# Gathering the first expert's rows tile by tile, with GpSimd making a middle part

## The chip, the cores and the metric

The kernel runs on one core of a Trainium2 chip. The metric is the time of one execution on the device, in microseconds (us), the median of several runs. Engines are named as in the profile: PE is TensorE's matmul (PEld its weight load), DVE is VectorE, ACT is ScalarE, POOL is GpSimd, SP is SyncE, which here only issues DMAs.

## The reference, cut to what matters

One decoder block over 256 tokens of width 1024: attention and convolution mixers, then a mixture of 32 experts with the top 4 chosen for each token, then a gated embedding and a final norm. The part that the change touches is the entry to the experts:

```
h = h + merged @ w_o                       # mixers done
xt = rmsnorm(h, norm_ffn)                  # 256 x 1024
logits = xt @ w_router + b_router          # 256 x 32
top_val, top_idx = top_k(logits, 4)
# tokens are sorted by expert; each expert takes its rows:
#   g = x_e @ w_gate[e] + b_gate[e];  u = x_e @ w_up[e] + b_up[e]
#   out += gate * ((clip(u) + 1) * swish(min(g, 7))) @ w_down[e] + b_down[e]
```

All 32 experts' matrices, 12 MB each in float32, are read from memory once.

## The kernel before, in words

The 256 tokens are two tiles of 128 (t = 0, 1). Every engine has its own hand-ordered instruction list; they meet at semaphores. SP's DMA order is hand-written too: expert weights come in 2 MB chunks, six per expert, into a ring of six places, and the chunk of the next expert is issued when PE has used the place (`chunk_used`, L333). Ahead of that loop SP issues a few "kept" pieces of later experts (L588), each when its place is free, the last of them when both tiles' parts are ready (`parts_ready`).

Each tile of normalised rows is written as three bf16 parts, so that a selection product of bf16 parts keeps float32 accuracy. The high part is made by ACT (`bf16_part(t, 0)`, L1196), the remainder of it by DVE in one instruction (`middle_part(t)`, L1608), the middle part by ACT from this (`bf16_part(t, 1)`, L1193), and the low part by DVE (`last_part(t)`, L1614).

Routing on DVE is a chain of small instructions on 128 x 32 values: `top(t)` (L1564 to L1569) and `choose(t)` (L1572 to L1579), which ends in `routed`, a 0/1 matrix. PE multiplies it by a triangular matrix (L919 to L923, into bank 2), which counts for each token its rank within each expert; DVE turns that into `ranks` (L1636, L1638), and `dve_select` (L425, L428) compares the ranks of expert 0 with slot numbers, which gives the 0/1 selection `sel`. PE gathers expert 0's rows with it: `gather_first` (L945) multiplies 6 pieces (2 tiles, 3 parts) by the selection, 8 matmuls for a piece. DVE then scales the result into `xT` (`dve_take`, L435), and PE starts on expert 0's gate weights (`pe_expand`, L374).

The order around the change, before: PE does the second tile's transposes and logits, 8 matmuls that compute nothing (`pe_stay_warm`, L417), the ranks of both tiles, 6 more such matmuls, then all 48 gather matmuls. DVE does `top(1)`, `choose(1)`, `middle_part(1)`, the ranks of both tiles, the selection of both tiles, `last_part(1)`. POOL does nothing here but a power of -0.5 for each tile's mean square (L639, `power_rows(1)`), and waits for the next norm.

Of the kernel before, what the change touches and what calls it, by code (L numbers as in the profile page):

```python
# [19 lines left out]
ALU = mybir.AluOpType  # L20
# [3 lines left out]
P = 128  # L24
# [7 lines left out]
def build_block(nc, x, p, norm_mix, w_in, b_forget, w_attn_out, conv_w, conv_b, conv_ln_g, conv_ln_b,  # L32
# [39 lines left out]
    with ExitStack() as ctx:  # L72
# [204 lines left out]
        def tap(j, m):  # L277
# [26 lines left out]
            conv_turned ln_step ln_pow ln_ready ln_back silu_arg silu_ready gates_sig  # L304
            branch_a branch_c merge_step merge_sum merged_high merged wo_high wo_low wo_done h_mid first_rows half_mean
            pple_turned pT_ready proj_done ple_ready part_step part_a 
            logits_done routed_ready gates3_ready route_step rank_done ranks_ready route_exp gatesT_done gatesT_ready flag_ready
            bias_part bias_ready parts_ready
            sel_ready gathered xT_ready gslot_ready selT_ready gclip_ready gsig_ready gglu uclip h_ready
            turned hT_ready y_ready combined chunk_used  # L310
# [100 lines left out]
            pe_combine_tile(pe, i, b, 0, first)  # L411
            pe_combine_tile(pe, i, b, 1, first).then_inc(s["combined"], 1)

        def pe_stay_warm(times):

            for _ in range(times):
                nc.tensor.matmul(bank_x[:, :], ident_b[:], ident_b[:].unsqueeze(1).broadcast_to([P, 4, P]),  # L417
                                 start=True, stop=True)

        def dve_select(dve, i, e, b, chunk, back):  # L420
# [198 lines left out]
        @block.gpsimd  # L619
        def _(pool):  # L620
            n = [0]

            def const(ins):
                n[0] += 1
                ins.then_inc(s["consts"], 1)
                pool.wait_ge(s["consts"], n[0])

            def masked(t, op, fill, base, pattern, mult):
                const(nc.gpsimd.affine_select(out=t, in_=t, compare_op=op, fill=fill, base=base, pattern=pattern,
                                              channel_multiplier=mult))  # L630

            const(nc.gpsimd.memset(mhalf[:], -0.5))
            for t in (ident, ident_b):
                const(nc.gpsimd.memset(t[:], 0.0))
                masked(t[:], ALU.not_equal, 1.0, 0, [[-1, P]], 1)

            def power(ready, count, out, in_, done):
                pool.wait_ge(s[ready], count)
                nc.gpsimd.tensor_tensor(out, in_, mhalf[:, 0:out.shape[1]], ALU.pow).then_inc(s[done], 1)  # L639

            def power_rows(norm):
                for t in range(NT):
# [12 lines left out]
            const(nc.gpsimd.memset(before_b[:], 1.0))  # L655
            masked(before_b[:], ALU.is_gt, 0.0, 0, [[1, P]], -1)
            const(nc.gpsimd.iota(slot_id[:].rearrange("p c a s -> p (c a s)"),
                                 pattern=[[SLOTS, CHUNKS], [0, 2], [1, SLOTS]], base=0, channel_multiplier=0,
                                 allow_small_or_imprecise_dtypes=True))
            const(nc.gpsimd.memset(expert_hot[:], 0.0))  # L660
            for part in range(3):
                masked(expert_hot[:], ALU.not_equal, 1.0, -part * E, [[-1, E]], 1)
            const(nc.gpsimd.memset(reg_f[:, 0:512], 0.0))
            assert n[0] == N_CONST, n[0]

            power("ln_step", 4, stat[:, 28:30], stat[:, 26:28], "ln_pow")
            power_rows(1)
            power_rows(2)
            power_rows(3)

# [2 lines left out]
        def _(pe):  # L673
# [185 lines left out]
            def turn_rows(t, half, ready, count, group=GROUP):  # L859

                pe.wait_ge(s[ready], count)
                for c in range(4):
                    k = half * 4 + c
                    last = nc.tensor.transpose(bank[4 + 2 * t + half][:, c * P:(c + 1) * P],
                                               h[:, t, features(k, group)], ident[:])
                last.then_inc(s["x_turned"], 1)
# [42 lines left out]
            for n in range(2):  # L909
                out_product(1, KD - 2, n)  # L910
                out_product(1, KD - 1, n).then_inc(s["wo_done"], 1)
            turn_rows(1, 0, "h_mid", 3)
            turn_rows(1, 1, "h_mid", 4)
            route_logits(1, 0)
            route_logits(1, 1)
            pe_stay_warm(8)

            pe.wait_ge(s["routed_ready"], 2)
            nc.tensor.matmul(bank[2][:, 0:E], before_b[:], routed[:, 0, :], start=True, stop=True)  # L919
            nc.tensor.matmul(bank[2][:, E:2 * E], ones_b[:], routed[:, 0, :], start=True, stop=False)  # L920
            nc.tensor.matmul(bank[2][:, E:2 * E], before_b[:], routed[:, 1, :], start=False, stop=True)
            for t in range(NT):
                last = nc.tensor.matmul(bank[2][0:1, 2 * E:3 * E], ones_b[:, 0:1], routed[:, t, :], start=t == 0,  # L923
                                        stop=t == NT - 1)
            last.then_inc(s["rank_done"], 1)
            pe_stay_warm(6)


            def gather(i, e, b):
                pe_gather(pe, i, b)  # L930
                pe_gather_gates(i, e, b)

            def gather_first():

                nc.tensor.matmul(bank_x[:, :], ident_b[:], slot_id[:, 0, 0, 0:1].broadcast_to([P, HALF]),
                                 start=True, stop=True)
                pe.wait_ge(s["sel_ready"], 1)
                order = [(0, 0), (0, 1), (0, 2), (1, 0), (1, 1), (1, 2)]
                for t, part in order:
                    if part == 2 or t == 0:  # L940
                        pe.wait_ge(s["parts_ready"], t + 1)
                    else:
                        pe.wait_ge(s["part_a"], 2 * t + part + 1)
                    for k in range(KD):
                        last = nc.tensor.matmul(bank_x[:, k * SLOTS:(k + 1) * SLOTS], x_parts[:, t, part, features(k)],  # L945
                                                sel[:, 0, t, 0, :], start=False, stop=True,
                                                skip_group_check=True)
                last.then_inc(s["first_rows"], 1)

            def first_pass():  # L950
                gather_first()
                pe.wait_ge(s["bias_ready"], 1)
                pe_expand(pe, 0, 0, 0)
                pe.wait_ge(s["gates3_ready"], 1)
                pe_gather_gates(0, 0, 0)
                for t in range(NT):
                    last = nc.tensor.transpose(bank[3][0:E, t * P:(t + 1) * P], gate_w[:, t, :], ident[:])
                last.then_inc(s["gatesT_done"], 1)
                pe_expand(pe, 0, 0, 1)
                pe.wait_ge(s["gslot_ready"], 1)  # L960
                gather(1, 1, 1)
                pe_turn(pe, 0)
                pe_down(pe, 0, 2)
                pe.wait_ge(s["gatesT_ready"], 1)
                pe.wait_ge(s["flag_ready"], 1)
                pe_expand(pe, 1, 1, 0)
                pe_expand(pe, 1, 1, 1)
                pe_combine(pe, 0, 0, True)
                gather(2, 2, 0)
                pe_turn(pe, 1)  # L970
                pe_down(pe, 1, 3)
                one(2, 2, 0)
# [351 lines left out]
        def _(dve):  # L1324
# [231 lines left out]
            def route(ins):  # L1556
                link(ins, "route_step", rstep)
# [54 lines left out]
            def last_part(t):  # L1612
# [15 lines left out]
            nc.vector.tensor_scalar(stat[:, 3:4], stat[:, 9:10], 1.0 / D, stat[:, 10:11], ALU.mult,  # L1628
                                    ALU.add).then_inc(s["mean_sq"], 1)
            take_turned(3, g_ffn, 8, hnT_ffn)  # L1630
            top(1)
            choose(1)
            middle_part(1)

            dve.wait_ge(s["rank_done"], 1)
            route(nc.vector.scalar_tensor_tensor(out=ranks[:], in0=bank[2][:, 0:NT * E].rearrange("p (t e) -> p t e", t=NT),  # L1636
                                                 scalar=1.0, in1=routed[:], op0=ALU.add, op1=ALU.mult))
            nc.vector.tensor_scalar(ranks[:], ranks[:], -1.0, None, ALU.add).then_inc(s["ranks_ready"], 1)  # L1638
            dve.wait_ge(s["ranks_ready"], 1)

            def first():
                dve_select(dve, 0, 0, 0, 0, 2)
                last_part(1)
                dve_take(dve, 0, 0, "first_rows")
                weigh(0)
# [116 lines left out]
```

## Time and profile before

| | |
|---|---|
| median of 3 runs | 1152.45 us (1152.35 to 1152.79) |
| the profiled execution | 1152.39 us, span 1150.6 us |
| PE busy | 1067.8 us, 93% |
| DVE, ACT, POOL busy | 316.6, 192.2, 12.1 us |
| memory read | 438.17 MB, 382 GB/s over the span |
| the chain that ended last | PE 51%, DMA 44% |

Times within the span are counted from its start. A row's "idle before" is time in which the engine waited ahead of the instruction, with what ended it.

### The profile page before, as it was taken

What the parts mean: (1) busy time and instruction counts of PE and PEld (TensorE: products, weight loads), DVE (VectorE), ACT (ScalarE), POOL (GpSimd) and SP (SyncE); (2) the same over time, 40 slices, a digit from 0 to 9 for tenths busy, and PEclk for the clock granted to TensorE, in tenths of its full rate; (3) what the DMA queues carried; (4) which work ended last, traced back from release to release, by engine and by line L of the source; (5) the groups of instructions that cost most, each with busy time, mean ns of one, the idle gap of its engine ahead of it and who ended that gap; (6) DMA issues with size and microseconds to landing.
All of it is one profiled execution on the core that took longest, in us unless ns stands there. A gap on an engine that the chain in (4) does not pass through costs nothing.

```text
span 1150.6 us, 15944 instructions
## 1 busy us (share of the span) xinstructions
PE 1067.8 (93%) x6773; PEld 513.5 (45%) x6774; DVE 316.6 (28%) x610; ACT 192.2 (17%) x356; POOL 12.1 (1%) x35
## 2 busy tenths in 40 slices
PE   8999999999989988888999999998988888889887
PEld 6999887333333333333333333333333333333336
DVE  5989597211111111111111111111111111111137
ACT  5554243101000000000001111100000000000024
POOL 2000000000000000000000000000000000000000
PEclk9999999999999999999999999999999999999999
DMA  9845576999999999999999999999999999999980
GB/s 298 260 147 220 194 298 253 396 427 427 428 428 428 428 429 428 428 428 428 428 428 428 426 427 427 427 426 428 427 427 428 428 428 428 428 427 428 429 359 37
DMA packets 52835, 439.93 MB, mean 382 GB/s; under 512 B 5019, under 2 KB 23987, under 8 KB 27572
## 3 DMA queue, kind: packets, MB, share of 16 engines
q1 hardware_dynamic: 52500, 438.19, 91.7%
q10 hardware_dynamic: 288, 1.05, 0.2%
q8 instruction: 38, 0.62, 0.2%
q14 instruction: 9, 0.07, 0.0%
HBM read 438.17 MB, written 1.05 MB: 382 GB/s over the span
## 4 chain that ended last, share of the span: by engine, by line
PE 51%; DMA 44%; issue 2%; DVE 1%; ACT 1%; POOL 0%; POOLq 0%; DVEq 0%
DMA ring_low<-in_w_up 42%; PE bank L374 21%; PE bank L730 9%; PE bank L395 7%; PE bank L828 2%; DMA ring_low<-in_w_ple_gate 2%; PE bank L405 2%; PE bank L341 2%; PE bank L854 2%; PE bank L1033 1%; PE bank L891 1%; ACT wide L463 1%; PE bank L382 1%; PE bank L360 1%; PE bank L758 0%
## 5 line engine op out<-in xcount | busy, mean ns | idle before, releaser
L374 PE MATMUL bank<-ring_low,wide 128*64 128x512 f32 x2000 | 450.8, 597 | 46.3 <-DMA ring_low<-in_w_up 42.6
L374 PEld LDWEIGHTS bank<-ring_low,wide 128*64 128x64 f32 x2000 | 138.3, 137 | 337.3 <-issue 239.8
L395 PE MATMUL bank<-ring_high,wide 128*64 128x512 f32 x1024 | 226.8, 595 | 21.3 <-ACT wide L463 21.3
L440 DVE TENSOR_SCALAR wide<-bank 128x512 f32<-128x512 f32 x32 | 22.1, 691 | 458.8 <-PE bank L374 458.8
L395 PEld LDWEIGHTS bank<-ring_high,wide 128*64 128x64 f32 x1024 | 70.7, 137 | 155.9 <-issue 127.6
L730 PE MATMUL bank<-x_parts_r,w_parts_r 128*128 128x256 f32 x480 | 87.8, 285 | 0.0
L444 DVE TENSOR_SCALAR wide<-bank 128x512 f32<-128x512 f32 x32 | 22.1, 691 | 220.7 <-PE bank L374 220.7
L730 PEld LDWEIGHTS bank<-x_parts_r,w_parts_r 128*128 128x128 f32 x480 | 74.7, 192 | 1.5 <-issue 1.5
L457 ACT ACTIVATE wide<-bank 128x256 f32<-128x256 bf16 x32 | 12.2, 382 | 348.7 <-PE bank L351 348.7
L730 PE MATMUL bank<-x_parts_r,ring_parts 128*128 128x256 f32 x240 | 67.8, 283 | 0.0
L405 PE MATMUL bank<-wide 64*128 64x512 f32 x256 | 63.9, 616 | 0.2 <-ACT wide L468 0.2
L341 PEld LDWEIGHTS bank<-sel,wide 128*128 128x128 bf16 x1488 | 52.0, 118 | 23.6 <-issue 23.6
L453 ACT ACTIVATE wide<-wide 128x512 f32<-128x512 f32 x32 | 20.2, 630 | 241.5 <-DVE wide L440 241.5
L468 ACT ACTIVATE wide<-bank,gate_slot 128x512 f32<-128x512 f32 x32 | 22.0, 686 | 222.8 <-PE bank L395 222.8
L341 PE MATMUL bank<-sel,wide 128*128 128x64 bf16 x1488 | 55.3, 198 | 0.0
L1385 DVE SCALAR_TENSOR_TENSOR reg_d<-reg_d,params 128x256 f32<-128x256 f32 x120 | 48.8, 477 | 0.0
L730 PEld LDWEIGHTS bank<-x_parts_r,ring_parts 128*128 128x128 f32 x240 | 46.0, 192 | 0.0
L435 DVE TENSOR_TENSOR wide<-bank,params 128x512 f32<-128x512 f32 x32 | 22.1, 691 | 75.6 <-PE bank L351 75.1
L130 DVE TENSOR_TENSOR ring_parts<-ring_low,w_parts_r 128x2048 fp32r<-128x2048 f32 x17 | 38.9, 2286 | 5.4 <-ACT w_parts_r L1086 5.4
L405 PEld LDWEIGHTS bank<-wide 64*128 64x128 f32 x256 | 21.9, 186 | 40.6 <-issue 39.8
L1086 ACT ACTIVATE w_parts_r<-ring_low 128x2048 fp32r<-128x2048 f32 x17 | 32.4, 1907 | 4.9 <-DMA ring_low<-in_w_in 4.9
L442 DVE TENSOR_TENSOR wide<-wide 128x512 f32<-128x512 f32 x32 | 22.1, 692 | 22.3 <-ACT wide L453 22.3
(254 smaller groups left out, 692.8 us busy)
## 6 DMA issues: line engine op xcount, KB each, us to landing
ring_high<-in_w_down SPq DMA_DIRECT2D x64, 2048.0 KB, 21.8
ring_low<-in_w_up SPq DMA_DIRECT2D x64, 2048.0 KB, 25.6
ring_low<-in_w_gate SPq DMA_DIRECT2D x61, 2048.0 KB, 24.4
ring_low<-in_w_in SPq DMA_DIRECT2D x18, 1024.0 KB, 8.8
wide<-in_w_o SPq DMA_DIRECT2D x2, 2048.0 KB, 10.6
ring_low<-in_w_ple_gate SPq DMA_DIRECT2D x4, 1024.0 KB, 24.3
ring_low<-in_w_attn_out SPq DMA_DIRECT2D x1, 2048.0 KB, 7.7
ring_low<-in_w_conv_out SPq DMA_DIRECT2D x1, 2048.0 KB, 8.2
```

Of the source, the lines that this page charges most:

```text
L130: nc.vector.tensor_tensor(ring_parts[:, n % FRONT, :], ring_low[:, n % FRONT, :], w_parts_r[:, n % 4, :], ALU.subtract).then_inc(s["w_low" ...
L341: last = nc.tensor.matmul(bank_x[:, k * SLOTS:(k + 1) * SLOTS], x_parts[:, t, part, features(k)], sel[:, b, t, 0, :], start=n == 0, stop=n ...
L374: last = nc.tensor.matmul(dst[n * 64:(n + 1) * 64, :], xT[:, GROUP * c + kk, :], at[:, col + n * HALF:col + (n + 1) * HALF], start=False, ...
L395: last = nc.tensor.matmul(bank_y[n * 64:(n + 1) * 64, :], hT[:, k % 4, (k // 4) * 64:(k // 4 + 1) * 64], ring_slot(slot)[:, kk * D + n * H ...
L405: last = nc.tensor.matmul(acc_bank[t][n][:, :], selT[n * 64:(n + 1) * 64, b, t * P:(t + 1) * P], y_sb[n * 64:(n + 1) * 64, :], start=first ...
L435: nc.vector.tensor_tensor(xT, bank_x[:, :].rearrange("p (k s) -> p k s", k=KD), bcast(g_ffn, SLOTS), ALU.mult).then_inc(s["xT_ready"], 1)
L440: nc.vector.tensor_scalar(g_clip, bank_g[:, :], SWIGLU_LIMIT, None, ALU.min).then_inc(s["gclip_ready"], 1)
L730: last = nc.tensor.matmul(dst[:, j * BLK:(j + 1) * BLK], a, b, start=k == 0 and q == 0, stop=k == KD - 1 and q == len(products) - 1)
L828: last = nc.tensor.matmul(bank[first_bank + m // 2][:, (m % 2) * T:(m % 2 + 1) * T], out_mat(mat)[:, k, m * P:(m + 1) * P], rows[:, k, :], ...
L854: last = nc.tensor.matmul(bank[4 + 2 * t + n][:, :], merged_parts[mp][:, k, t * P:(t + 1) * P], w_o_part(wp, k)[:, n * HALF:(n + 1) * HALF ...
L1086: nc.scalar.activation(w_parts_r[:, n % 4, :], ring_low[:, n % FRONT, :], ACT.Copy).then_inc(s["w_high"], 1)
L1385: ins = nc.vector.scalar_tensor_tensor(out=conv[:, m, :], in0=z_pad[:, m, j:j + T], scalar=tap(j, m), in1=conv[:, m, :], op0=ALU.mult, op1 ...
```

## The change

POOL takes over the second tile's middle part, as two instructions (a product and a subtraction) in place of DVE's one. The first tile's ranks, its selection and its 24 gather matmuls are put ahead of the second tile's routing; the second tile's rank and selection follow on their own. PE's matmuls that compute nothing go from 8 and 6 to 5 and 2, and write to another bank.

```diff
         # gpsimd, behind power_rows(1)
+            pool.wait_ge(s["rstd"], 2 * NT)
+            nc.gpsimd.tensor_tensor(rows_ffn[1], h[:, 1, :], stat[:, 5:6].broadcast_to([P, D]),
+                                    ALU.mult).then_inc(s["rows_scaled"], 1)
+            pool.wait_ge(s["rows_scaled"], 1)
+            pool.wait_ge(s["part_a"], 3)
+            nc.gpsimd.tensor_tensor(rows_ffn[1], rows_ffn[1], x_parts[:, 1, 0, :],
+                                    ALU.subtract).then_inc(s["part_step"], 1)
         # tensor
             turn_rows(1, 0, "h_mid", 3)
+            pe.wait_ge(s["routed_ready"], 1)
+            nc.tensor.matmul(bank[2][:, 0:E], before_b[:], routed[:, 0, :], start=True,
+                             stop=True).then_inc(s["rank_first"], 1)
             turn_rows(1, 1, "h_mid", 4)
             route_logits(1, 0)
             route_logits(1, 1)
-            pe_stay_warm(8)
+            nc.tensor.matmul(bank_x[:, :], ident_b[:], slot_id[...], start=True, stop=True)
+            pe.wait_ge(s["sel_first"], 1)
+            gather_first(0)
+            pe_stay_warm(5, bank_g)
             pe.wait_ge(s["routed_ready"], 2)
-            nc.tensor.matmul(bank[2][:, 0:E], before_b[:], routed[:, 0, :], start=True, stop=True)
             ...
             last.then_inc(s["rank_done"], 1)
-            pe_stay_warm(6)
+            pe_stay_warm(2, bank_g)
             def first_pass():
-                gather_first()
+                pe.wait_ge(s["sel_ready"], 1)
+                gather_first(1).then_inc(s["first_rows"], 1)
         # vector
             take_turned(3, g_ffn, 8, hnT_ffn)
+            def rank_rows(t):
+                route(nc.vector.scalar_tensor_tensor(out=ranks[:, t, :], in0=bank[2][:, t * E:(t + 1) * E], scalar=1.0,
+                                                     in1=routed[:, t, :], op0=ALU.add, op1=ALU.mult))
+                nc.vector.tensor_scalar(ranks[:, t, :], ranks[:, t, :], -1.0, None,
+                                        ALU.add).then_inc(s["ranks_ready"], 1)
+                dve.wait_ge(s["ranks_ready"], t + 1)
+            def select_rows(t):
+                return nc.vector.tensor_scalar(sel[:, 0, t]..., slot_id[:, 0]..., ranks[:, t, 0:1], None, ALU.is_equal)
+            dve.wait_ge(s["rank_first"], 1)
+            rank_rows(0)
+            select_rows(0).then_inc(s["sel_first"], 1)
+            nc.vector.tensor_scalar(hot[:, 0, :], expert_hot[...], 1.0, None, ALU.mult)
             top(1)
             choose(1)
-            middle_part(1)
             dve.wait_ge(s["rank_done"], 1)
-            route(... ranks of both tiles ...)
+            rank_rows(1)
             def first():
-                dve_select(dve, 0, 0, 0, 0, 2)
+                select_rows(1).then_inc(s["sel_ready"], 1)
                 last_part(1)
                 dve_take(dve, 0, 0, "first_rows")
```

## Rows read from the trace of the kernel before

**Rows 1.** The page: DMA over the span in 40 slices, the chain by line.

```profile
DMA  9845576999999999999999999999999999999980
DMA ring_low<-in_w_up 42%; PE bank L374 21%; PE bank L730 9%; PE bank L395 7%; PE bank L828 2%; DMA ring_low<-in_w_ple_gate 2%; PE bank L405 2%; PE bank L341 2%; PE bank L854 2%; PE bank L1033 1%; PE bank L891 1%; ACT wide L463 1%; PE bank 
```

**Rows 2.** Stretches: span, PE, PEld, DVE, ACT, POOL busy, clock, DMA share, GB/s.

```profile
204.00:206.00 2.00, 2.00 (x12) 0.72 (x10) 0.00 (x0) 0.00 (x0) 0.00 (x0) 1.00 0.69 164
210.00:300.00 90.00, 87.25 (x586) 34.91 (x584) 14.18 (x30) 8.49 (x22) 0.00 (x0) 1.00 1.01 428
```

**Rows 3.** Timeline of SP's DMA issues, 198 to 208 us: start, duration of the issue.

```profile
198.86 0.33 SPq L588 DMA_DIRECT2D reg_b<-in_w_gate  x1
203.98 3.76 SPq L333 DMA_DIRECT2D ring_low<-in_w_gate  x2
```

**Rows 4.** Timeline, 191 to 199 us: start, duration, engine, line, idle before.

```profile
191.17 0.68 DVE L1340 TENSOR_TENSOR reg_b<-bank,params 128x512 f32<-128x512 f32 x1
191.33 0.54 POOL L639 TENSOR_TENSOR stat<-stat,mhalf 128x1 f32<-128x1 f32 x1 [10.02 <-DVE stat L1628]
191.90 1.15 ACT L1196 ACTIVATE wide<-h,stat 128x1024 bf16<-128x1024 f32 x1 [0.97 <-POOL stat L639]
192.87 1.89 PE L417 MATMUL bank<-ident_b 128*128 128x512 bf16 x8
193.12 0.25 DVE L1564 SCALAR_TENSOR_TENSOR reg_f<-bank,stat,b_router_sb 128x32 f32<-128x32 f32 x1 [1.28 <-issue]
193.64 0.24 DVE L1567 TENSOR_SCALAR reg_f<-reg_f,top 128x32 f32<-128x32 f32 x1
194.96 0.19 DVE L1576 TENSOR_TENSOR routed<-reg_f 128x32 bf16<-128x32 f32 x1
195.21 1.27 DVE L1608 SCALAR_TENSOR_TENSOR reg_b<-h,stat,wide 128x1024 f32<-128x1024 f32 x1
195.38 0.20 PE L923 MATMUL bank<-routed,ones_b 128*1 128x32 bf16 x2
196.41 0.21 DVE L1636 SCALAR_TENSOR_TENSOR ranks<-bank,routed 128x64 f32<-128x64 f32 x1
196.52 1.06 ACT L1193 ACTIVATE wide<-reg_b 128x1024 bf16<-128x1024 f32 x1 [3.47 <-DVE reg_b L1608]
196.88 0.19 DVE L425 TENSOR_SCALAR hot<-expert_hot 96x64 bf16<-96x64 f32 x1
197.00 0.41 DVE L428 TENSOR_SCALAR sel<-slot_id,ranks 128x128 bf16<-128x128 bf16 x2
197.46 1.89 PE L945 MATMUL bank<-sel,wide 128*128 128x64 bf16 x48 [0.48 <-DVE sel L428]
197.61 1.22 DVE L1614 TENSOR_TENSOR wide<-reg_b,wide 128x1024 bf16<-128x1024 f32 x1 [0.21 <-ACT wide L1193]
```

**Rows 5.** POOL's groups, 0 to 16 us: line, names, shapes, count, busy, mean ns.

```profile
L629 POOL TENSOR_SCALAR_AFFINE_SELECT head_hot<-head_hot 128x8 bf16<-128x8 bf16 x3 | 0.6, 192 | 0.4
L629 POOL TENSOR_SCALAR_AFFINE_SELECT ident<-ident 128x128 f32<-128x128 f32 x1 | 0.3, 292 | 0.2 <-POOL ident L634 0.2
```

**Rows 6.** Timeline, 7.8 to 15 us, DVE beside POOL.

```profile
7.88 0.75 DVE L1332 TENSOR_SCALAR reg_e<-h,stat 128x1024 f32<-128x1024 f32 x1 [0.67 <-POOL stat L639]
8.05 0.71 POOL L647 MEMSET ones_r<- 1x128 f32 x1
13.01 1.23 DVE L1364 TENSOR_TENSOR x_parts_r<-hnT,x_parts_r 128x1024 fp32r<-128x1024 f32 x1
13.30 1.00 POOL L629 TENSOR_SCALAR_AFFINE_SELECT expert_hot<-expert_hot 96x32 f32<-96x32 f32 x1
14.45 0.21 POOL L629 TENSOR_SCALAR_AFFINE_SELECT expert_hot<-expert_hot 96x32 f32<-96x32 f32 x1
```

**Rows 7.** Around 1030 us: PE's timeline, and one stretch with its clock.

```profile
1030.19 0.41 PE L360 MATMUL bank<-reg_a,hot 96*64 96x512 bf16 x2 [2.80 <-issue]
1031.00:1032.00 1.00, 1.00 (x6) 0.50 1.07 459
```

More of the change, by code:

```diff
@@ L306, in build_block @@
             pple_turned pT_ready proj_done ple_ready part_step part_a
-            logits_done routed_ready gates3_ready route_step rank_done ranks_ready route_exp gatesT_done gatesT_ready flag_ready
+            logits_done rows_scaled rank_first sel_first routed_ready gates3_ready route_step rank_done ranks_ready route_exp gatesT_done gatesT_ready flag_ready
             bias_part bias_ready parts_ready
@@ L412, in pe_combine, with pe_stay_warm @@
             pe_combine_tile(pe, i, b, 1, first).then_inc(s["combined"], 1)
-        def pe_stay_warm(times):
+        def pe_stay_warm(times, where=bank_x):
             for _ in range(times):
-                nc.tensor.matmul(bank_x[:, :], ident_b[:], ident_b[:].unsqueeze(1).broadcast_to([P, 4, P]),
+                nc.tensor.matmul(where[:, :], ident_b[:], ident_b[:].unsqueeze(1).broadcast_to([P, 4, P]),
                                  start=True, stop=True)
@@ L915, in _, with gather_first @@
             route_logits(1, 1)
-            pe_stay_warm(8)
-            pe.wait_ge(s["routed_ready"], 2)
-            nc.tensor.matmul(bank[2][:, 0:E], before_b[:], routed[:, 0, :], start=True, stop=True)
[L920 to L925, printed above, removed]
-            pe_stay_warm(6)
[L929 to L939, printed above, removed]
+            def gather_first(t):
+                for part in range(3):
                     if part == 2 or t == 0:
@@ L947, in gather_first, with gather @@
                                                 skip_group_check=True)
-                last.then_inc(s["first_rows"], 1)
+                return last
+            nc.tensor.matmul(bank_x[:, :], ident_b[:], slot_id[:, 0, 0, 0:1].broadcast_to([P, HALF]),
+                             start=True, stop=True)
+            pe.wait_ge(s["sel_first"], 1)
+            gather_first(0)
+            pe_stay_warm(5, bank_g)
+            pe.wait_ge(s["routed_ready"], 2)
+            nc.tensor.matmul(bank[2][:, E:2 * E], ones_b[:], routed[:, 0, :], start=True, stop=False)
+            nc.tensor.matmul(bank[2][:, E:2 * E], before_b[:], routed[:, 1, :], start=False, stop=True)
+            for t in range(NT):
+                last = nc.tensor.matmul(bank[2][0:1, 2 * E:3 * E], ones_b[:, 0:1], routed[:, t, :], start=t == 0,
+                                        stop=t == NT - 1)
+            last.then_inc(s["rank_done"], 1)
+            pe_stay_warm(2, bank_g)
+            def gather(i, e, b):
+                pe_gather(pe, i, b)
+                pe_gather_gates(i, e, b)
             def first_pass():
-                gather_first()
+                pe.wait_ge(s["sel_ready"], 1)
+                gather_first(1).then_inc(s["first_rows"], 1)
                 pe.wait_ge(s["bias_ready"], 1)
@@ L1630, in _ @@
             take_turned(3, g_ffn, 8, hnT_ffn)
+            def rank_rows(t):
[5 more added lines that the diff above has]
+            def select_rows(t):
+                return nc.vector.tensor_scalar(sel[:, 0, t].rearrange("p a s -> p (a s)"),
+                                               slot_id[:, 0].rearrange("p a s -> p (a s)"), ranks[:, t, 0:1], None,
+                                               ALU.is_equal)
+            dve.wait_ge(s["rank_first"], 1)
+            rank_rows(0)
+            select_rows(0).then_inc(s["sel_first"], 1)
+            nc.vector.tensor_scalar(hot[:, 0, :], expert_hot[:, 0:1].broadcast_to([3 * E, SLOTS]), 1.0, None, ALU.mult)
             top(1)
             choose(1)
-            middle_part(1)
             dve.wait_ge(s["rank_done"], 1)
[L1636 to L1639, printed above, removed]
+            rank_rows(1)
             def first():
-                dve_select(dve, 0, 0, 0, 0, 2)
+                select_rows(1).then_inc(s["sel_ready"], 1)
                 last_part(1)
```

## The prediction

> **What bounds the kernel now.** I read the page first. DMA is nine tenths busy or more from the eighth slice on, almost to the end, and the longest entry of the chain is a weight transfer, 42% [rows 1]. The stretches agree: from 210 us DMA moves 428 GB/s without a pause [rows 2]. An expert's six chunks take longer to move than to use, so from there on the end is fixed by when this stream starts. The last hole in it is seen at 204 to 206 us, 164 GB/s [rows 2]: SP issues the first ring chunk of the loop at 203.98, when PE has used the first gate chunk [rows 3], and what was issued before (the kept piece at 198.86 is the last large one) is by then nearly through. So every microsecond by which PE starts expert 0 earlier or later is a microsecond at the end, as long as the hole is there. Of the hole this row shows (1 - 164 / 428) x 2 = 1.2 us, and it has edges beside; its size caps a gain, and a loss has no cap.
>
> What sets expert 0's start is read from the timeline [rows 4]. Two arms meet. The selection: `routed` for tile 1 ends at 195.15, PE's ranks at 195.58, but DVE is in the middle part (195.21 to 196.48) and takes the ranks only at 196.41; both selections end at 197.41, the 48 gather matmuls run from 197.46 to 199.35. The parts: middle part to 196.48, ACT 196.52 to 197.58, low part 197.61 to 198.83, and the last 8 matmuls after it. 40 of the 48 at an average of 1.89 / 48 = 0.04 us take to about 199.0, the low part ends at 198.83: the arms are level, and shortening one alone gives nothing.
>
> **The change on the selection arm, if nothing collides.** Tile 0's ranks (196.88 - 196.41 = 0.47 for the two instructions with gaps), selection (half of 0.41) and `hot` (0.19), about 0.9 us, go into DVE's idle 1.28 us ahead of 193.12, behind the take that ends at 191.85 [rows 4]. They cost nothing there, 0.4 us is spare. PE's early rank matmul and the zeroing matmul (0.2 us each) stand before and behind the logits and hold up nobody on a path. Then 24 gather matmuls (0.95 us) and 5 empty ones (5 x 1.89 / 8 = 1.2 us) end at about 195.3, as `routed` comes (195.15). Behind it: ranks at PE 0.45, DVE 0.45 without waiting for the middle part, one selection 0.2: ready at 196.4 in place of 197.4. Then 24 matmuls in place of 48: the arm ends at 197.45, 1.9 us earlier. Dropping empty matmuls (8 to 5, 6 to 2) costs nothing here but activity of PE (last rival).
>
> **The parts arm.** It now hangs on two POOL instructions of 128 x 1024 with two inputs. POOL's gap between dependent instructions is 14.45 - (13.30 + 1.00) = 0.15 us [rows 6], so the product starts at 191.87 + 0.15 = 192.02; the high part that the subtraction wants is there at 193.05 [rows 4] and does not bind. Before has no large POOL arithmetic, so I bound t, the time of one. One input and one output cost (292 - 192) / 120 = 0.83 ns per element above about 0.19 us [rows 5]; 1024 elements are 1.04 us if the second input is free (lower end; DVE needs 1.22 to 1.27 for it [rows 4]), 1.89 if the inputs come one after the other, 2.74 if the output does too (upper end). I take 2.3, the middle of the last two, since a second input is unlikely to be free on an engine that is not faster than DVE with one.
>
> By the Trainium skill (GPSIMD Engine Reference, section Elementwise — side-by-side cycle accounting) a two-input float32 instruction of 2048 elements takes 4497 ns; scaled to 1024, an estimate of some 2.25 us.
>
> If POOL only had to be waited for, the subtraction would end at 192.02 + 2.3 + 0.15 + 2.3 = 196.77, against 196.48 for DVE's single instruction: 0.3 us late, and the arm carries that through unchanged (ACT 1.06, low part 1.22, 8 matmuls).
>
> **The collision.** DVE and POOL hold each other up. A POOL select of 96 x 32 takes 0.21 us alone (14.45), but 1.00 us when it starts at 13.30 under a DVE instruction with two inputs in SBUF, and it ends at 14.30, 0.06 after that one (13.01 + 1.23) [rows 6]. A memset of one partition took 0.71 us under DVE's one-input 128 x 1024 instruction and ended 0.13 after it, 8.76 against 8.63; that form runs 1024 elements in 0.75 us where two inputs need 1.23, so it is in a faster mode that uses more ports [rows 6]. The late one waits for the whole of the early one. No row shows DVE waiting for POOL, as every POOL instruction so far is short. I take it to be the same both ways: whichever is in, the other waits to its end.
>
> The Trainium skill says so (SBUF — State Buffer, section Who interferes with whom): the shared pair of ports is an exclusive lock, taken by a DVE instruction in a two-port mode or with two SBUF inputs, and "the other fully blocks". The rows agree for POOL behind DVE: 1.00 us in place of 0.21.
>
> Which DVE instructions are hit: the "-1" on the ranks, the selections, `hot`, the two comparisons, the scan and the two instructions behind it, the subtraction for the exponent. Free are those that read PSUM (L1564, L1636), the maximum and the sum. With t = 2.3:
>
> - 191.85 to 192.10 rank product (PSUM, free). 192.02 to 194.32 POOL's product. The "-1" waits and ends at 194.40 (0.08 behind POOL, of the 0.06 and 0.13 read above). DVE's selection of tile 0 could begin at 194.43, POOL's subtraction at 194.47: a race.
> - POOL in front: subtraction to 196.77, selection to 196.85, `hot` to 197.0, routing of tile 1 195.15 - 193.12 = 2.03, to 199.05; ranks at PE 0.5 (195.15 to 195.58, and a gap), ranks on DVE 0.47, selection 0.23, to 200.25; the low part stands behind this selection on DVE, 1.22, to 201.48. Before: 198.83. 2.65 us later.
> - DVE in front: selection and `hot` to 194.85, subtraction about 194.9 to 197.2; the first two routing instructions run, the comparison waits to 197.28; from the end of the first comparison to `routed` took 1.27 (193.88 to 195.15), to 198.55; then 0.5 + 0.47 + 0.23 + 1.22, to 200.96. 2.15 us later.
>
> The middle is 2.4 us. By then ACT's middle part (197 to 198.3) is long done: the bound has moved from the parts to DVE's order, in which the low part comes last. Nothing else covers it: SP's kept piece waits for the same low part and is 2.4 us later, the first ring chunk is issued at 203.98 + 2.4 = 206.4, the hole in the DMA stream grows by as much, and the whole stream behind it follows. Sum: 1152.39 + 2.4 = 1154.8 for an execution like the profiled one; this lies 0.06 under the median of 1152.45, so 1154.8 stands for the median too. With t from 1.89 to 2.74 both holds change, -0.8 to +0.9: 1153.8 to 1156.0 over both races.
>
> **Rivals.**
>
> *POOL gives way, DVE does not wait.* Then the rows above are all there is: DVE keeps its times, POOL's instructions are held for 0.1 to 0.5 us by the small ones. The parts arm is 0.3 to 0.8 us late, the selection arm early and idle: 1152.7 to 1153.2, no measurable change. For it: only this direction is in the rows. Against: waiting for the whole instruction looks like a lock.
>
> *POOL is quick.* With t of 1.04 and no waiting of DVE the subtraction ends at 194.3, the selection arm binds, 1.9 us earlier: 1150.5, which is the most the change can give. With the lock, t of 1.04 makes 1152.3 to 1153. Against: nothing makes the second input free.
>
> *The clock falls.* Once in the steady part PE stood idle for 2.80 us ahead of 1030.19, and its granted clock was then 0.50, 1.2 GHz in place of 2.4 [rows 7]. If POOL wins the race, PE has nothing from about 193.1 (192.87 and the zeroing matmul) to the first selection at 196.85, 3.7 us, and less filling afterwards. At half clock the 24 + 5 matmuls take 2.1 us more and stand ahead of the ranks, of which 1 to 1.5 us shows, and some of the first gate chunk 1 us more: 1156.3 to 1158. It decides only where PE's idle time passes about what the row shows.
>
> The full 1.9 us also needs the hole to be that long; if the 1.2 us of the one row are all of it, the most is 1151.2. This belongs to the same case.
>
> **How the numbers follow.** Waiting both ways, clock kept: 0.56, 1154.8 with 1153.8 to 1156.0. POOL gives way: 0.22. Clock falls as well: 0.14. POOL quick: 0.06. The rest, 0.02, anything. The range 1152.4 to 1157.2 leaves out the quick case and the far end of the clock case. What can be told from no change is about 0.2%, 2.3 us, so the line is at 1154.75: half of the likeliest case lies above it (0.28), with all of the clock case (0.14): slower 0.43. Faster needs more than the 1.9 us that the arms can give: 0.03. Same 0.54.
>
> **What would show it.** DVE's "-1" on tile 0's ranks or its first selection, 0.2 us long before, at 1 to 2.4 us and ending with a POOL product; POOL's two instructions at 1.9 to 2.7 us; tile 1's low part behind the selection and ending near 201.2; first ring chunk issued near 206.4; DMA as before from there. I am wrong if DVE's small instructions keep their 0.2 us beside POOL, if a POOL instruction is under 1.5 us, or if the first ring issue moves and the end does not.

## The result and the profile after

The changed kernel takes 1155.43 us (median of 8 runs, 1153.89 to 1155.98) against 1152.28 us for the kernel before (8 runs, 1150.6 to 1152.79). The ratio is 1.0028 with a 95% interval of 1.0019 to 1.0037: slower, by 3.2 us. The runs of either kernel scatter by 2 us, partly ahead of the change: in the profiles below, GpSimd's power instruction (L639), with which the changed stretch begins, starts anywhere from 189.6 to 191.6 us. So two intervals carry the argument: from the start of this power instruction to SP's first issue of a ring chunk (L333), called the first interval, and from there to the end of the span.

| kernel | power starts | first ring issue | interval | span | from the issue to the end |
|---|---|---|---|---|---|
| before | 191.33 | 203.98 | 12.65 | 1150.6 | 946.6 |
| after | 191.34 | 206.97 | 15.63 | 1153.9 | 946.9 |

Of the 3.3 us by which the span is longer, 2.98 stand in the first interval, and the second, 0.3 longer, carries them to the end. DMA's row of the page (40 slices of the span) and its share in stretches (span, PE, PEld, DVE, ACT, POOL busy, clock, DMA share, GB/s) say the same for the kernel after:

```profile
DMA  9845576999999999999999999999999999999980
206.00:208.00 2.00, 2.00 (x12) 0.68 (x10) 0.74 (x5) 0.00 (x0) 0.00 (x0) 1.00 0.45 123
210.00:300.00 90.00, 87.25 (x592) 35.04 (x590) 15.57 (x32) 9.80 (x27) 0.00 (x0) 1.00 1.01 428
300.00:1110.00 810.00, 742.45 (x4568) 278.36 (x4568) 107.49 (x217) 70.87 (x170) 0.00 (x0) 1.00 1.01 428
```

The steady stream moves 428 GB/s as before [rows 2]; the hole that stood at 204 to 206 us [rows 2] is now at 206 to 208, deeper. A second hole stands ahead of it, at 200 to 204 us (57 and 102 GB/s in the stretches further down; before 332 and 274): SP's kept piece is late by 2.99 us, too, 201.85 against 198.86.

The timeline of the kernel after around the change (start, duration, engine, line, operands, idle before) answers to [rows 4]:

```profile
191.34 0.54 POOL L639 TENSOR_TENSOR stat<-stat,mhalf 128x1 f32<-128x1 f32 x1 [10.04 <-DVE stat L1639]
191.96 1.89 POOL L669 TENSOR_TENSOR reg_b<-h,stat 128x1024 f32<-128x1024 f32 x1
193.93 2.12 POOL L673 TENSOR_TENSOR reg_b<-reg_b,wide 128x1024 f32<-128x1024 f32 x1
191.78 0.18 DVE L1645 SCALAR_TENSOR_TENSOR ranks<-bank,routed 128x32 f32<-128x32 f32 x1
191.99 1.90 DVE L1647 TENSOR_SCALAR ranks<-ranks 128x32 f32<-128x32 f32 x1
193.93 2.17 DVE L1653 TENSOR_SCALAR sel<-slot_id,ranks 128x128 bf16<-128x128 bf16 x1
196.12 0.24 DVE L1575 SCALAR_TENSOR_TENSOR reg_f<-bank,stat,b_router_sb 128x32 f32<-128x32 f32 x1
197.95 0.19 DVE L1587 TENSOR_TENSOR routed<-reg_f 128x32 bf16<-128x32 f32 x1
200.00 0.19 DVE L1645 SCALAR_TENSOR_TENSOR ranks<-bank,routed 128x32 f32<-128x32 f32 x1 [1.70 <-PE bank L950]
200.22 0.18 DVE L1647 TENSOR_SCALAR ranks<-ranks 128x32 f32<-128x32 f32 x1
200.44 0.25 DVE L1653 TENSOR_SCALAR sel<-slot_id,ranks 128x128 bf16<-128x128 bf16 x1
200.61 1.22 DVE L1625 TENSOR_TENSOR wide<-reg_b,wide 128x1024 bf16<-128x1024 f32 x1
196.09 1.06 ACT L1204 ACTIVATE wide<-reg_b 128x1024 bf16<-128x1024 f32 x1 [3.02 <-POOL reg_b L673]
196.16 1.47 PE L935 MATMUL bank<-sel,wide 128*128 128x64 bf16 x24 [3.11 <-DVE sel L1653]
197.44 2.32 PE L417 MATMUL bank<-ident_b 128*128 128x512 bf16 x5
201.85 0.33 SPq L588 DMA_DIRECT2D reg_b<-in_w_gate  x1
206.97 0.35 SPq L333 DMA_DIRECT2D ring_low<-in_w_gate  x1
```

The same instruction of DVE, the "-1" of L1647, is there twice: 1.90 us at 191.99 and 0.18 us at 200.22. The first ends at 193.89, 0.04 behind GpSimd's product (193.85). The selection of L1653 takes 2.17 us at 193.93 and ends 0.05 behind the subtraction (196.05), against 0.25 us at 200.44. DVE is listed as busy all that time; only the mean of its form shows that it waits. The second thing is PE's: it had nothing for 3.11 us (193.05 to 196.16), and 5 empty matmuls then took 2.32 us, where 8 took 1.89 before [rows 4]. The stretches of PE (span, busy, clock, DMA share, GB/s) show why:

```profile
193.00:194.00 1.00, 0.05 (x1) 0.93 0.95 410
194.00:195.00 1.00, 0.00 (x0) 0.50 1.07 459
196.00:198.00 2.00, 1.84 (x26) 0.50 0.96 317
200.00:202.00 2.00, 1.59 (x21) 0.83 0.16 57
202.00:204.00 2.00, 1.55 (x14) 1.00 0.55 102
```

The granted clock is 0.50 (1.2 GHz) from about 193.9, 0.8 us behind PE's last matmul, to about 200.6; over expert 0's gate weights, from 203.12 on, it is 1.00 again. The matmuls run in order, so gather and empties put off the rank product; DVE waits 1.70 us for it, up to 200.00.

### The profile page after: what moved, and what is told of

Read it like the earlier page. It is cut to its first block, busy times and chain, and to the rows that moved or that the text cites. A ratio compares the mean times of both kernels' runs of the same rounds, so it can differ in the third digit from the quotient of the medians.

```text
span 1153.9 us, 15935 instructions
## 1 busy us (share of the span) xinstructions
PE 1067.9 (93%) x6766; PEld 513.8 (45%) x6767; DVE 319.4 (28%) x611; ACT 192.4 (17%) x356; POOL 16.2 (1%) x37
## 4 chain that ended last, share of the span: by engine, by line
PE 51%; DMA 44%; issue 2%; DVE 1%; ACT 1%; POOL 0%; POOLq 0%; DVEq 0%
DMA ring_low<-in_w_up 42%; PE bank L374 21%; PE bank L737 9%; PE bank L395 7%; PE bank L835 2%; DMA ring_low<-in_w_ple_gate 2%; PE bank L405 2%; PE bank L341 2%; PE bank L861 2%; PE bank L1044 1%; PE bank L898 1%; ACT wide L463 1%; PE bank L382 1%; PE bank L360 1%; PE bank L417 0%
## 5 line engine op out<-in xcount | busy, mean ns | idle before, releaser
L374 PE MATMUL bank<-ring_low,wide 128*64 128x512 f32 x2000 | 450.7, 597 | 45.9 <-DMA ring_low<-in_w_up 41.8
L374 PEld LDWEIGHTS bank<-ring_low,wide 128*64 128x64 f32 x2000 | 138.4, 137 | 336.8 <-issue 239.7
L435 DVE TENSOR_TENSOR wide<-bank,params 128x512 f32<-128x512 f32 x32 | 22.1, 692 | 75.6 <-PE bank L351 75.1
```

The source lines that it names most:

```text
L374: last = nc.tensor.matmul(dst[n * 64:(n + 1) * 64, :], xT[:, GROUP * c + kk, :], at[:, col + n * HALF:col + (n + 1) * HALF], start=False, ...
L435: nc.vector.tensor_tensor(xT, bank_x[:, :].rearrange("p (k s) -> p k s", k=KD), bcast(g_ffn, SLOTS), ALU.mult).then_inc(s["xT_ready"], 1)
```

## The experiments

In all of them the first interval is the reading. Each is from a single profiled execution, so where the clock fell in it, the figure is that execution's. Where it did not fall ahead of expert 0, PE starts on the gate weights (L374) 8.80 us behind the power instruction in the kernel before, 8.82 and 8.83 in the first two experiments: so near do profiles agree, where the medians leave 1 us open.

**Middle part back on DVE.** Everything else of the change stays.

```diff
-            (GpSimd's product and subtraction)
             choose(1)
+            middle_part(1)
             dve.wait_ge(s["rank_done"], 1)
```

> The changed kernel with the second tile's middle part back on DVE, behind its routing; ranks, selection and gather stay tile by tile. Theory (DVE and GpSimd wait for each other's whole instructions): DVE's '-1' and first selection are back at 0.2 us, the low part of tile 1 ends near 198.8, the first ring chunk is issued within 0.3 us of 203.98, and the time is that of the kernel before, within 0.5 us. The 24 gather matmuls saved behind the selection gain nothing, as the low part ends last. Rival (the order tile by tile costs in itself, more small instructions on DVE and PE): the time stays 1.5 us or more above before.

Measured: 1153.24 us against 1151.38 (ratio 1.0015, 1.0006 to 1.0024). The interval is 14.32 us (189.80 to 204.12), 1.67 over before. DVE's timeline is what the theory said, the time is not:

```profile
190.45 0.18 DVE L1640 TENSOR_SCALAR ranks<-ranks 128x32 f32<-128x32 f32 x1
190.66 0.25 DVE L1646 TENSOR_SCALAR sel<-slot_id,ranks 128x128 bf16<-128x128 bf16 x1
196.10 1.23 DVE L1618 TENSOR_TENSOR wide<-reg_b,wide 128x1024 bf16<-128x1024 f32 x1 [0.52 <-ACT wide L1197]
195.63 0.93 PE L928 MATMUL bank<-sel,wide 128*128 128x64 bf16 x16 [1.06 <-DVE sel L1646]
197.38 0.46 PE L928 MATMUL bank<-sel,wide 128*128 128x64 bf16 x8 [0.81 <-DVE wide L1618]
198.00:199.00 1.00, 0.55 (x4) 0.78 1.04 336
199.00:200.00 1.00, 1.00 (x4) 0.50 0.85 295
200.00:202.00 2.00, 2.00 (x6) 0.51 0.96 399
```

The small instructions are short again (two lines of tile 0), and the low part ends 7.5 us behind the power instruction's start (197.33 - 189.80) as it did before (198.83 - 191.33 = 7.5): the arms are level, as predicted. But the clock fell over expert 0's first chunk (last three lines, PE's stretches), after gaps of 1.06 and 0.81 us between which PE did little: PE starts on the chunk in time (198.62 - 189.80 = 8.82), and SP's issue follows 5.50 us later in place of 3.85. The expectation of "within 0.5 us" missed; the rival's number came out, for a reason that neither had named.

**The same, PE kept busy.** To see whether that is all the clock. Six empty matmuls stand behind the ranks again, as before, and four more where before had none.

```diff
-            pe_stay_warm(2, bank_g)
+            pe_stay_warm(6, bank_g)
                 for part in range(3):
+                    if part == 2 and t:
+                        pe_stay_warm(4, bank_g)
```

> The middle part on DVE and the order tile by tile, as in e1_dve_middle, with TensorE kept busy: 6 empty matmuls behind tile 1's ranks in place of 2, and 4 more ahead of tile 1's low part products. Theory (what e1_dve_middle lost, 1.7 us, is only the clock that fell to 0.5 over expert 0's first chunk): clock 1.00 throughout, 12.65 us from the start of GpSimd's power instruction to the first ring issue, as in the kernel before, and the time within 0.5 us of before. Rival (something else in the order tile by tile costs): the time from the power instruction stays 1 us or more longer though the clock is 1.00.

Measured: interval 12.68 us (190.16 to 202.84), before 12.65; 1152.22 us against 1151.63, ratio 1.0002 (0.9993 to 1.0011); the clock is 1.00 in every microsecond from 192 to 207 (PE's stretch: span, busy, clock, DMA share, GB/s).

```profile
192.00:207.00 15.00, 14.23 (x111) 1.00 0.89 336
```

So the order tile by tile costs nothing and gains nothing; what it loses as written is the clock. PE has less to do there for two reasons, 7 empties in place of 14 and 24 gather matmuls moved ahead; which of them counts was not separated.

**GpSimd kept, PE kept busy while it waits.**

```diff
             nc.tensor.matmul(bank_x[:, :], ident_b[:], slot_id[...], start=True, stop=True)
+            pe_stay_warm(14, bank_g)
             pe.wait_ge(s["sel_first"], 1)
```

> The changed kernel with 14 matmuls that compute nothing put ahead of PE's wait for the first selection, so that PE is busy from 193.1 to 196.1 us. Theory: of the 3.0 us lost, about 1.4 are TensorE's clock, which falls in that idle time; here the clock stays at 1.00 (2.4 GHz), tile 1's ranks are read by DVE near 198.6 in place of 200.0, the first ring chunk is issued near 205.6 in place of 206.97, and the time is 1.6 us above before. Rival (all of the loss is DVE's waiting for GpSimd, the clock hides behind it): ranks near 200.0 and 3 us above before.

Measured: interval 14.21 us (191.57 to 205.78), 1.56 over before and 1.42 under after; 1153.93 us, ratio 1.0020 (1.0011 to 1.0029).

```profile
192.19 1.89 POOL L669 TENSOR_TENSOR reg_b<-h,stat 128x1024 f32<-128x1024 f32 x1
192.21 1.90 DVE L1648 TENSOR_SCALAR ranks<-ranks 128x32 f32<-128x32 f32 x1
194.15 2.18 DVE L1654 TENSOR_SCALAR sel<-slot_id,ranks 128x128 bf16<-128x128 bf16 x1
197.21 1.24 PE L417 MATMUL bank<-ident_b 128*128 128x512 bf16 x5
198.80 0.19 DVE L1646 SCALAR_TENSOR_TENSOR ranks<-bank,routed 128x32 f32<-128x32 f32 x1 [0.29 <-PE bank L951]
```

DVE is held as in the kernel after, the 5 empties take 1.24 us in place of 2.32, and DVE waits 0.29 us for the ranks in place of 1.70. The clock is 1.00 from 192 to 206. The loss of 2.98 us of the two profiled executions is split: 1.56 from the holding, 1.42 from the clock, which fell in PE's wait for the held selection. The other executions bear this out by their mean granted clock: 0.994 or less in six of the eight of the kernel after, in none of the eleven here and in none of the 29 of the kernel before beside them. The medians do not give the same split: this version's is 2.55 us above before, with 1.56 in the interval; some 0.4 of the rest lies behind the ring issue and 0.2 outside the span.

**GpSimd beside, for nobody.** DVE makes the middle part; GpSimd makes its two instructions into a spare place.

```diff
-            nc.gpsimd.tensor_tensor(rows_ffn[1], h[:, 1, :], stat[:, 5:6].broadcast_to([P, D]), ALU.mult)
+            nc.gpsimd.tensor_tensor(wide[:, 3584:4608], h[:, 1, :], stat[:, 5:6].broadcast_to([P, D]), ALU.mult)
             (the subtraction likewise)
             choose(1)
+            middle_part(1)
                 (cut)
+                dve.wait_ge(s["rows_scaled"], 2)
                 dve_take(dve, 0, 0, "first_rows")
```

> As the first run of this set (middle part on DVE), and GpSimd makes its two 128 x 1024 instructions all the same, at the same moment and with the same reads, but into a spare place that nobody reads. Theory: DVE's '-1' and selection take about 1.9 and 2.1 us again, though nothing depends on GpSimd, and the time is 2.5 to 3.2 us above before. Rival (the loss comes by the parts' dependency on GpSimd, not by a shared port): DVE's small instructions keep 0.2 us and the time is that of before.

Measured: 1154.57 us against 1151.38, ratio 1.0030 (1.0018 to 1.0042), and an interval of 17.40 us, 4.75 over before. The median is 3.19 us above before, at the upper end of what was expected. The profiled execution was the slowest of the six (1157.87). PE starts on the gate weights 11.85 us behind the power instruction, in the kernel after 11.78; the other 1.70 us come over expert 0's first chunk, where the clock is 0.50 once more (from about 203.3 to 206.7).

```profile
191.97 1.89 POOL L669 TENSOR_TENSOR wide<-h,stat 128x1024 f32<-128x1024 f32 x1
192.00 1.90 DVE L1647 TENSOR_SCALAR ranks<-ranks 128x32 f32<-128x32 f32 x1
193.95 2.12 POOL L673 TENSOR_TENSOR wide<-wide 128x1024 f32<-128x1024 f32 x1
193.94 2.17 DVE L1653 TENSOR_SCALAR sel<-slot_id,ranks 128x128 bf16<-128x128 bf16 x1
```

DVE waits for instructions whose result nobody reads. One wait for them was added, ahead of DVE's take (L435), and is long met there: the subtraction ends at 196.07, the take starts at 202.45. A late part, a semaphore or a queue as the cause of the 1.90 and 2.17 us is out.

**Only the GpSimd part, in the old order.**

```diff
             choose(1)
-            middle_part(1)
+            (GpSimd's product and subtraction behind power_rows(1))
```

> The kernel before with one change, the second tile's middle part on GpSimd (product and subtraction) in place of DVE; ranks, selections and gather of both tiles together, 8 and 6 empty matmuls as before. Theory (each engine waits for the other's whole instruction): the product, from 191.96, holds DVE's first comparison little (to 193.9), the subtraction then holds one DVE instruction for about 2 us, tile 1's routing ends near 197.3 in place of 195.15, the first ring issue comes 1.2 to 1.8 us later than before, more where the clock falls. Rival (only the new order exposes DVE to GpSimd): DVE's routing keeps its times and the start moves by less than 0.3 us.

Measured: interval 14.01 us (190.18 to 204.19), 1.36 over before; 1154.05 us against 1151.63, ratio 1.0021 (1.0011 to 1.0030). The product is nearly over when DVE's first comparison comes; the second comparison takes 1.99 us (192.94 to 194.93) under the subtraction (192.77 to 194.89).

```profile
192.77 2.12 POOL L673 TENSOR_TENSOR reg_b<-reg_b,wide 128x1024 f32<-128x1024 f32 x1
192.94 1.99 DVE L1575 TENSOR_SCALAR reg_f<-reg_f,top 128x32 f32<-128x32 f32 x1
191.00:192.00 1.00, 1.00 (x9) 0.79 1.03 442
192.00:195.00 3.00, 3.00 (x9) 0.50 0.95 407
```

One hold in place of two, and behind it the 48 gather matmuls (1.75 us) still stand in one piece; they start 0.4 us behind the selection (197.40), as the six empties ahead of them end only at 197.76. The clock fell here too (last two lines, PE's stretches), from about 191.6 to 195.0, with PE busy all the while; nobody waited for the 8 empties that it slowed, which end at 195.29, before `routed` at 195.92. So the GpSimd part loses alone, too, and not by the clock.

**DVE in front.** GpSimd's product waits for tile 0's selection.

```diff
             pool.wait_ge(s["rstd"], 2 * NT)
+            pool.wait_ge(s["sel_first"], 1)
```

> The changed kernel, with GpSimd's product made to wait until DVE has made tile 0's selection, so that DVE is in front at the first meeting. Theory (whoever is in holds the other; two GpSimd instructions of 1.9 and 2.1 us cannot be put beside DVE's routing without costing it): '-1' and first selection take 0.2 us, the 24 gather matmuls start near 193, but now the product holds tile 1's first comparison and the subtraction the second or a later instruction for about 2 us; 1.3 to 2.3 us more than before between the power instruction and the first ring issue (12.65 us there), more where the clock falls behind the routing. Rival (only the lost race at 192 costs): within 0.5 us of before.

Measured: 1155.27 us against 1152.42, ratio 1.0027 (1.0015 to 1.0038); interval 15.37 us, 2.72 over before, outside the 1.3 to 2.3 expected without the clock, which fell again (0.50 from about 197.1 to 203.8, at the end of 2.65 us with nothing for PE). PE starts on the gate weights 10.14 us behind the power instruction, 1.34 later than before, with the 24 gather matmuls behind the ranks already at half clock (1.75 us, the first 24 took 0.96); the other 1.38 come over the chunk at half clock.

```profile
192.25 1.89 POOL L670 TENSOR_TENSOR reg_b<-h,stat 128x1024 f32<-128x1024 f32 x1 [0.72 <-DVE sel L1654]
192.79 0.25 DVE L1576 SCALAR_TENSOR_TENSOR reg_f<-bank,stat,b_router_sb 128x32 f32<-128x32 f32 x1 [0.59 <-issue]
193.07 0.20 DVE L1578 MAX8 top<-reg_f 128x8 f32<-128x32 f32 x1
193.31 0.87 DVE L1579 TENSOR_SCALAR reg_f<-reg_f,top 128x32 f32<-128x32 f32 x1
194.22 2.12 POOL L674 TENSOR_TENSOR reg_b<-reg_b,wide 128x1024 f32<-128x1024 f32 x1
194.21 2.16 DVE L1580 TENSOR_SCALAR reg_f<-reg_f,top 128x32 f32<-128x32 f32 x1
```

Tile 0's selection is free now, and the two comparisons of tile 1 pay: 0.87 - 0.24 and 2.16 - 0.24, 2.55 us. Not every instruction of DVE is held: under the product, the one that reads PSUM (L1576) took 0.25 us, as in [rows 4], and the maximum (L1578) 0.20, and the comparison behind them stood until the product's end. Neither ahead of DVE's first selection nor behind it did 4 us of GpSimd fit beside DVE's routing. The second pair also shows that both engines may be recorded as started while one waits: DVE's start of 194.21 is ahead of GpSimd's 194.22, and yet DVE is the one that is held.

**GpSimd that only writes.** Middle part on DVE; GpSimd does two memsets.

```diff
+            nc.gpsimd.memset(wide[:, 3584:5632], 0.0).then_inc(s["rows_scaled"], 1)
+            pool.wait_ge(s["rows_scaled"], 1)
+            nc.gpsimd.memset(wide[:, 3584:5632], 0.0).then_inc(s["rows_scaled"], 1)
             (cut: middle_part(1) on DVE, and the same wait ahead of DVE's take as above)
```

> As e1_dve_middle (middle part on DVE), and GpSimd does two memsets of 128 x 2048 at the same moment, which write and read nothing, into a spare place. Theory (DVE's one-input instructions in their fast mode use the shared ports for reading and writing, so any GpSimd instruction holds them): the '-1' or the selection of tile 0 takes 1 to 2 us while a memset runs, but DVE's instructions with two inputs do not wait. Rival (only GpSimd's reads are in the way): all of DVE's small instructions keep 0.2 us.

One run, 1155.48 us; interval 15.10 us, 2.45 over before. The clock is 0.50 from about 196.9 to 200.3 in it, so 2.45 is not the price of the holding alone.

```profile
192.08 1.81 POOL L669 MEMSET wide<- 128x2048 f32 x1
192.12 1.79 DVE L1644 TENSOR_SCALAR ranks<-ranks 128x32 f32<-128x32 f32 x1
193.94 1.80 POOL L671 MEMSET wide<- 128x2048 f32 x1
193.95 1.84 DVE L1650 TENSOR_SCALAR sel<-slot_id,ranks 128x128 bf16<-128x128 bf16 x1
194.22 1.66 DVE L1572 SCALAR_TENSOR_TENSOR reg_f<-bank,stat,b_router_sb 128x32 f32<-128x32 f32 x1
```

A GpSimd instruction that reads nothing holds DVE's `tensor_scalar` just as long, 1.79 and 1.84 us. The last line is the instruction that reads PSUM, which was not held in the run before; here it stands in DVE's order behind the held ones, is recorded as started all the same, and ends after the selection (195.88 against 195.79). A long record can so be another's wait. The other half of the expectation stays untested: the memsets were over (195.74) before DVE's first instruction with two SBUF inputs came (196.93).

**Halves, no GpSimd.** A try at a better kernel: tile 1's parts in halves of 512 features, on ACT and DVE. The diff shows DVE's order; ACT's parts, PE's waits for them and the wait of SP's kept piece are in halves likewise.

```diff
+            middle_half(0)
             top(1)
             choose(1)
+            middle_half(1)
             dve.wait_ge(s["rank_done"], 1)
             rank_rows(1)
             def first():
                 select_rows(1).then_inc(s["sel_ready"], 1)
-                last_part(1)
+                last_half(0)
+                last_half(1)
```

> An attempt at a better kernel: no GpSimd work; ranks, selection and gather tile by tile; tile 1's high, middle and low parts are made in halves of 512 features, the first half of DVE's middle part ahead of tile 1's routing. Theory (only the parts' arm and DVE's order set the start): low parts end near 198.1, 8 matmuls less wait for the last of them, the first ring chunk is issued near 203.3 and the time is 0.7 us under before. Rival (DVE is full, and the first half delays routing by as much as it saves): within 0.2 us of before.

Measured: interval 11.66 us (189.63 to 201.29), 0.99 under before, but the medians are level: 1151.43 against 1151.38, ratio 0.9998 (0.9989 to 1.0007). With more empties behind the ranks, and some between the middle part's products and the low part's:

```diff
-            pe_stay_warm(2, bank_g)
+            pe_stay_warm(4, bank_g)
                 for part in range(3):
+                    if part == 2 and t:
+                        pe_stay_warm(2, bank_g)
```

> The version in halves, e6_halves, with 4 empty matmuls in place of 2 behind tile 1's ranks and 2 ahead of each tile 1 low part product. Theory: e6_halves started its stream 1.0 us earlier than before (11.66 us from the power instruction against 12.65), but its median shows nothing, since in part of its executions the clock falls there. With PE busier it falls less often: 11.7 us, and a median 0.7 to 1.0 us under before. Rival (the median is what it is, the earlier start is lost elsewhere): within 0.3 us of before.

Measured: interval 11.65 us (191.24 to 202.89), 1150.82 us against 1151.63, ratio 0.9992 (0.9983 to 1.0001). The earlier start is plain in both profiles, and the median is lower by the 0.8 us expected, but the ratio's interval just includes 1. It is the fastest version here; that it beats the kernel before is likely and not shown. That the clock is what cost the plain halves version its gain is not shown: its one profile has 1.00 throughout the stretch. The mean clocks speak for it: 0.995 in five of its eleven executions (1151.6 to 1153.04 us), 0.996 to 0.998 in the other six (1149.99 to 1151.43), and 0.995 in one of eleven with PE kept busy; but they do not tell where in the execution it fell.

The table, by the first interval:

| kernel | interval | against before | from the issue to the end |
|---|---|---|---|
| halves, PE busy | 11.65 | -1.00 | 947.2 |
| halves | 11.66 | -0.99 | 947.0 |
| tile by tile on DVE, PE busy | 12.68 | +0.03 | 947.0 |
| GpSimd part only | 14.01 | +1.36 | 946.9 |
| after, PE busy | 14.21 | +1.56 | 947.0 |
| tile by tile on DVE | 14.32 | +1.67 | 947.2 |
| GpSimd writes only | 15.10 | +2.45 | 946.8 |
| after, DVE in front | 15.37 | +2.72 | 946.7 |
| after | 15.63 | +2.98 | 946.9 |
| GpSimd beside | 17.40 | +4.75 | 947.1 |

The last column keeps within 0.6 us while the interval moves by 5.75: what is lost or won ahead of the ring is kept to the end, to 0.6 us. But for the slow profile of "GpSimd beside" and the single run of "GpSimd writes only", the medians lie 0.1 to 1.1 us further up against before than the interval does; 0.1 to 0.6 of that is in the last column, and what makes the rest is open.

## Why the prediction was right, and where it was not

**The forecast as a whole.** 1155.43 us lies within 1153.8 to 1156.0, and 1154.8 was near. By the prediction's own line of 1154.75 this is "slower", to which it gave 0.43, less than the 0.54 for "same": its likeliest call was not the one that came.

**What bounds.** Right: the end follows the first ring issue (last column). The issue came at 206.97, against 206.4 forecast.

**The collision.** Right, in the direction that no row of before had shown. The "-1" took 1.90 us and the first selection 2.17, each ending with a GpSimd instruction; GpSimd won the race. The rivals in which GpSimd gives way (0.22) or needs only 1.04 us (0.06) are out by the same lines. The Trainium skill's exclusive lock (SBUF — State Buffer, section Who interferes with whom) is borne out in both orders: GpSimd's select of 1.00 us behind DVE in [rows 6], DVE's "-1" of 1.90 us behind GpSimd here. That the instruction that reads PSUM and the maximum are free came out too (0.25 and 0.20 us under the product, with DVE in front).

**Its size.** The term t was too large: 2.3 us taken, 1.89 measured for the product and 2.12 for the subtraction. The first is the value worked out in the prediction for two inputs read one after the other [rows 5]; it took the middle between it and three streams in series. The Trainium skill's rate (GPSIMD Engine Reference, section Elementwise — side-by-side cycle accounting), an estimate of some 2.25 us for 1024 elements, lies above both; here the measurement decides, for a product with a one-column operand and a subtraction with a bf16 operand. For the race that GpSimd won the prediction had 2.65 us (2.4 is the middle of the two races); the holding measured is 1.56. Of the 1.09 us between them, t makes 0.41 + 0.18 = 0.59; the rest is in the small terms, such as shorter gaps between GpSimd's two (0.08 us, 0.15 taken) and behind them (0.04 and 0.05, 0.08 taken). In the rows, `routed` is 2.98 us later against the power instruction (197.95 - 191.34 = 6.61, before 194.96 - 191.33 = 3.63), of which 1.4 come back behind it, because the middle part is no longer in DVE's way.

**The clock.** This was a rival with a chance of 0.14, and the likeliest case said "clock kept". That step failed: the clock fell in the profiled execution, for 1.42 us. The rival's mechanism and the first term of its price held (PE without work, 3.11 us seen; 24 + 5 matmuls at half speed, 1 to 1.5 us of it to show); its second term, 1 us over the first gate chunk, did not come, as the clock was back. Its condition, an idle time of about the 2.80 us of [rows 7], did not hold: the clock fell 0.8 us into the wait. So 1154.8 came near 1155.43 by luck, through a hold that was 0.8 us too dear and a clock of 1.4 us that was left out; the rival's own 1156.3 to 1158 built on the same dear t.

**"Dropping empty matmuls costs nothing here."** Not safe as a term of the change. In the kernel after it does not show, since the clock had fallen and was back before expert 0, and with GpSimd kept and PE busy ahead it costs nothing either (1.00 throughout). With GpSimd out of the way the clock costs 1.65 of the 1.67 us of the first experiment, and eight more empties bring 12.68; how much of it is the dropped ones and how much the order was not separated.

**The arms.** Right: level before, so the early selection alone gains nothing (12.68 against 12.65). The gain of 1.9 us was not tried.

## What to carry to other kernels

Work moved to an idle GpSimd is not always beside DVE's: here DVE's `tensor_scalar` instructions between SBUF operands stood still while an instruction of GpSimd ran, even those of 128 x 32, and the one that reads PSUM and the maximum did not (those with two SBUF inputs were not seen at such a moment). Each meeting pays up to the full length of the GpSimd instruction. Look at the duration of a single instruction against its form elsewhere, as a held instruction is counted as busy. Where PE waits, its clock can be a second price that comes later and elsewhere: fill each new wait, and take filling out only with a look at the granted clock in the stretch behind it. And when the end is set by a stream, compare kernels by the time at which the stream starts, counted from a common instruction ahead of the change, beside the medians: it shows where the time goes, and the medians whether it comes out.

## What was not expected of the hardware

TensorE's clock fell to 0.50 without any long idle time: in the first experiment the longest gap of PE was 1.06 us, against the 2.80 us of [rows 7], and in "Only the GpSimd part" it fell at about 191.6 with PE busy 0.91 or more of every microsecond from 188 on, on matmuls of the kernel before, where it stayed at 1.00. Nor was the moment the same behind the same wait of 3.11 us: 193.9 in the kernel after, 196.5 with GpSimd beside. Why is open. And a GpSimd memset, which reads nothing, held DVE's 128 x 32 "-1" for 1.79 us in place of 0.18.
